# Transposes ahead of the scores in RWKV rounds, inverse copies on ScalarE, and a per-tile MoE combination

## What was changed

There are three parts. In the RWKV rounds the transposes come ahead of the scores, whose two kinds are computed one after the other; the score half that feeds the inverse is copied unmasked by ScalarE, and the others are masked two banks at a time. In all inverses both copies of a transpose (`Tt`, `TT`) go from VectorE to ScalarE. At the end of the MoE, ScalarE and VectorE mix the two gathered rows by their gates, one token tile at a time, TensorE transposes the result, and additions, squares and norm sums also go by token tiles; in layer 0 VectorE splits two weight blocks in full, of which GpSimd did the low parts before.

```diff
-        bank = [ctx.enter_context(nc.psum_tensor(f"bank{i}", [P, T], F32)) for i in range(8)]
+        banks = ctx.enter_context(nc.psum_tensor("banks", [P, 8, T], F32))
+        bank = [banks[:, i, :] for i in range(8)]
...
         def inv_act(act, r, bufs, between=None):
+            for g, (MT, Tt, TT, X, Cm) in enumerate(bufs):
+                act.wait_ge(S(f"inv_turned{g}"), 6 * r + 1)
+                nc.scalar.activation(Tt, bank[2 + g][:, :], ACT.Copy).then_inc(S(f"inv_t{g}"), 1)
             for li in range(1, 7):
                 for g, (MT, Tt, TT, X, Cm) in enumerate(bufs):
...
+                    if li > 1:
+                        act.wait_ge(S(f"inv_turned{g}"), 6 * r + li)
+                        nc.scalar.activation(TT, bank[4 + g][:, :], ACT.Copy).then_inc(S(f"inv_tt{g}"), 1)
...
         def inv_dve(dve, r, bufs, between=None):
...
-                if li > 1:
-                    for g, (MT, Tt, TT, X, Cm) in enumerate(bufs):
-                        dve.wait_ge(S(f"inv_turned{g}"), 5 * r + li - 1)
-                        nc.vector.tensor_copy(TT, bank[4 + g][:, :]).then_inc(S(f"inv_tt{g}"), 1)
...
+        def turned_pe(pe, q):
+            pe.wait_ge(S("b_scaled"), q + 1)
+            for b, src in ((4, proj[:, 24 + q, :]), (5, KM), (0, BM)):
+                for c in range(CH):
+                    mm = nc.tensor.transpose(bank[b][:, c * P:c * P + P], chunks(src)[:, c, :], ident)
+            mm.then_inc(S("b_turned"), 1)
+
+        def score_banks(g, first):
+            return banks[:, first + 4 * g:first + 4 * g + 2, :].rearrange("p b (c x n) -> p (b c) x n", c=2, x=2)
+
         def scores_pe(pe, q):
-            pe.wait_ge(S("b_scaled"), q + 1)
             if q >= 2:
                 pe.wait_ge(S("b_o"), CH * (q - 1))
+            for first, src in ((2, BM), (0, KM)):
+                if src is KM:
+                    pe.wait_ge(S("b_tok"), q + 1)
+                for c in range(CH):
                     for g in range(2):
                         sl = slice(64 * g, 64 * g + 64)
+                        mm = nc.tensor.matmul(score_banks(g, first)[:, c, :, :].rearrange("p x n -> p (x n)"), chunks(src)[sl, c, :],
+                                              KR[q % 3][sl, c, :, :].rearrange("p x n -> p (x n)"), start=True, stop=True)
+                mm.then_inc(S("b_scores"), 1)
+
+        def scores_act(act, q):
+            act.wait_ge(S("b_scores"), 2 * q + 1)
+            for g in range(2):
+                nc.scalar.activation(chunks(b_inv(q)[g][0]), score_banks(g, 2)[:, :, 0, :], ACT.Copy).then_inc(S(f"inv_mt{g}"), 1)
...
         def scores_dve(dve, step, q):
...
+            m_i, m_s = over4(incl), over4(strict)
             for g in range(2):
                 dve.wait_ge(S(f"inv_mt{g}"), 2 + q + 1)
+                nc.vector.tensor_tensor(chunks(b_scores(q, g)[1]), score_banks(g, 2)[:, :, 1, :], m_i, ALU.mult)
+            dve.wait_ge(S("b_scores"), 2 * q + 2)
+            for g in range(2):
+                strict_v, _, with_v = b_scores(q, g)
+                step(nc.vector.tensor_tensor(chunks(strict_v), score_banks(g, 0)[:, :, 0, :], m_s, ALU.mult))
+                if g == 0:
+                    inv_first_dve(dve, 2 + q, b_inv(q), 0)
+                step(nc.vector.tensor_tensor(chunks(with_v), score_banks(g, 0)[:, :, 1, :], m_i, ALU.mult))
+                if g == 0:
+                    inv_first_dve(dve, 2 + q, b_inv(q), 1)
...
 # MoE, VectorE
             if L == 0:
-                split_weights_dve(dve, B_CIN, low=False)
-            for k in range(DT):
-                dve.wait_ge(S("m_back"), DT * L + k + 1)
-                nc.vector.tensor_tensor(xT[:, k, :], xT[:, k, :], bank[k % 7][:, :], ALU.add).then_inc(S("m_added"), 1)
+                split_weights_dve(dve, B_CIN, lows=2)
+            for t in range(CH + 1):
+                if t < CH:
+                    dve.wait_ge(S(f"m_got{t}"), 32 * (L + 1))
+                    dve.wait_ge(S("m_scaled"), CH * L + t + 1)
+                    nc.vector.scalar_tensor_tensor(out=y1[:, t, :], in0=y2[:, t, :], scalar=gate2[:, t:t + 1], in1=y1[:, t, :],
+                                                   op0=ALU.mult, op1=ALU.add).then_inc(S("m_mixed"), 1)
+                if t > 0:
+                    dve.wait_ge(S("m_back"), CH * L + t)
+                    for half in range(2):
+                        dst = back_half(t - 1, half)
+                        nc.vector.tensor_tensor(dst, dst, chunks(back_bank(t - 1, half)[:, :]), ALU.add).then_inc(S("m_added"), 1)
...
 # MoE, ScalarE
+            for t in range(CH):
+                act.wait_ge(S(f"m_got{t}"), 32 * (L + 1))
+                nc.scalar.activation(y1[:, t, :], y1[:, t, :], ACT.Copy, scale=gate1[:, t:t + 1]).then_inc(S("m_scaled"), 1)
+                if t > 1:
+                    back_square_act(act, L, t - 2)
+            for t in (CH - 2, CH - 1):
+                back_square_act(act, L, t)
...
 # MoE, TensorE
-            pe.wait_ge(S("m_got0"), 64 * (L + 1))
-            for k in range(DT - 1):
-                combine(k, (0, 1))
...
+            for t in range(CH):
+                pe.wait_ge(S("m_mixed"), CH * L + t + 1)
+                if t == 3:
+                    pe.wait_ge(S("m_added"), 2 * (CH * L + 1))
+                for k in range(DT):
+                    mm = nc.tensor.transpose(back_bank(t, k // 4)[:, (k % 4) * P:(k % 4) * P + P], y1[:, t, k * P:k * P + P], ident)
+                mm.then_inc(S("m_back"), 1)
+                if t > 0:
+                    back_norm_pe(pe, L, t - 1)
+            back_norm_pe(pe, L, CH - 1)
```

More of the change, by code:

```diff
@@ L220, in project_pe, with split_weights_dve @@
             each_block(pe, first, count, body)
[L224 to L233, removed]
+        def split_weights_dve(dve, first, lows=1):
+            for b in (first, first + 1):
+                high_part(dve, 0, b)
+                if b < first + lows:
+                    dve.wait_ge(S("w_high"), BEFORE[b] + 1)
+                    nc.vector.tensor_tensor(w_lo[b % RING][:, :], ring[:, b % RING, :], w_hi[b % RING][:, :],
+                                            ALU.subtract).then_inc(S("w_split"), 1)
+            dve.wait_ge(S("w_split"), BEFORE[first] + lows)
         def high_part(dve, i, b):
@@ L333, in inv_pe @@
                         for c in range(CH):
-                            mm = nc.tensor.transpose(bank[g][:, c * P:c * P + P], chunks(TT)[:, c, :], ident)
-                        mm.then_inc(S(f"inv_t_ready{g}"), 1)
+                            mm = nc.tensor.transpose(bank[2 + g][:, c * P:c * P + P], chunks(TT)[:, c, :], ident)
+                        mm.then_inc(S(f"inv_turned{g}"), 1)
                         continue
@@ L391, in inv_pool, with inv_first_dve @@
                     nc.gpsimd.tensor_tensor(chunks(Cm), chunks(MT), over4(lvl[li]), ALU.mult).then_inc(S(f"inv_c{g}"), 1)
+        def inv_first_dve(dve, r, bufs, g):
+            MT, Tt, TT, X, Cm = bufs[g]
+            dve.wait_ge(S(f"inv_c{g}"), 7 * r + 1)
+            nc.vector.tensor_tensor(chunks(TT), over4(ident), chunks(Cm), ALU.subtract).then_inc(S(f"inv_tt{g}"), 1)
         def inv_dve(dve, r, bufs, between=None):
-            for g, (MT, Tt, TT, X, Cm) in enumerate(bufs):
[L395 to L399, removed]
             for li in range(1, 7):
-                if li > 1:
-                    for g, (MT, Tt, TT, X, Cm) in enumerate(bufs):
-                        dve.wait_ge(S(f"inv_turned{g}"), 5 * r + li - 1)
-                        nc.vector.tensor_copy(TT, bank[4 + g][:, :]).then_inc(S(f"inv_tt{g}"), 1)
                 if between:
@@ L577, in delta_round_dve @@
             dve.wait_ge(S("a_tok"), 2 * r + 2)
+            for g in range(2):
+                inv_first_dve(dve, r, a_bufs(r), g)
             inv_dve(dve, r, a_bufs(r), between)
@@ L825, in scores_pe @@
         def scores_pe(pe, q):
-            pe.wait_ge(S("b_scaled"), q + 1)
             if q >= 2:
                 pe.wait_ge(S("b_o"), CH * (q - 1))
-            for c in range(CH):
-                o = slice((c % 2) * 256, (c % 2) * 256 + 256)
-                for n, src in enumerate((BM, KM)):
+            for first, src in ((2, BM), (0, KM)):
+                if src is KM:
+                    pe.wait_ge(S("b_tok"), q + 1)
+                for c in range(CH):
                     for g in range(2):
@@ L833, in scores_pe @@
                         sl = slice(64 * g, 64 * g + 64)
[L834 to L841, removed]
@@ L842, in scores_pe @@
-            mm.then_inc(S("b_turned"), 1)
-            pe.wait_ge(S("b_tok"), q + 1)
+                        mm = nc.tensor.matmul(score_banks(g, first)[:, c, :, :].rearrange("p x n -> p (x n)"), chunks(src)[sl, c, :],
[5 more added lines that the diff above has]
+                nc.scalar.activation(chunks(b_inv(q)[g][0]), score_banks(g, 2)[:, :, 0, :], ACT.Copy).then_inc(S(f"inv_mt{g}"), 1)
@@ L845, in scores_dve @@
         def scores_dve(dve, step, q):
```

(56 more changed lines are left out.)

## The computation

```python
for layer in range(DEPTH):                       # DEPTH = 2
    h = rms_norm(x, norm_mix[layer])
    mix = deltanet_rwkv_mixer(h, ...) if layer % 2 == 0 else hgrn2_mixer(h, ...)
    x = x + mix
    x = x + memory_cross_attention(rms_norm(x, ...), rms_norm(mem, ...), ...)
    x = x + hierarchical_moe(rms_norm(x, ...), ...)
return rms_norm(x, norm_final)

# RWKV-7, per head (8 heads of 64), one token after another
sa = einsum('bhvk,bhk->bhv', state, -kk_t)
state = (state * w_t[:, :, None, :] + sa[..., None] * (kk_t * a_t)[:, :, None, :]
         + v_t[..., None] * k_t[:, :, None, :])
o_t = einsum('bhvk,bhk->bhv', state, r_t)

# MoE: top-1 group, top-2 experts in it, gates per token
hid = silu(x @ w1[e]) * (x @ w3[e]) * combine[:, e]      # for every expert e
y = sum over e of hid @ w2[e]
```

## The kernel as it stood

| what | before |
|---|---|
| median of 3 runs | 2136.91 us |
| the profiled execution's own time | 2139.29 us |
| its span in the profile | 2137.3 us |
| PE (TensorE matmul) busy | 1790.4 us, 84% |
| DVE (VectorE) busy | 870.8 us, 41% |
| ACT (ScalarE) busy | 459.7 us, 22% |
| POOL (GpSimd) busy | 519.5 us, 24% |
| mean granted TensorE clock | 0.913 |
| chain that ended last | PE 73%, DVE 15%, ACT 4%, issue 3%, DMA 3%, POOL 2% |

### Profiler output for the unedited kernel

One profiled execution on the slowest core, in us unless ns is written; L12 is line 12 of the kernel. 1 busy time (PEld: TensorE's weight loads), 2 busy tenths in 40 slices (PEclk: granted clock), 3 DMA queues, 4 the chain that ended last, 5 costly groups with the idle time before them and its releaser, 6 DMA issues.

```text
span 2137.3 us, 21396 instructions
## 1 busy us (share of the span) xinstructions
PE 1790.4 (84%) x7980; PEld 1267.7 (59%) x7980; DVE 870.8 (41%) x1427; ACT 459.7 (22%) x817; POOL 519.5 (24%) x334
## 2 busy tenths in 40 slices
PE   6997877668887998794999689977779997949995
PEld 3875666367774587472444468866645775624444
DVE  3177575566653122323222132679941313222222
ACT  2034312512211020311000111444430203110001
POOL 3432122033330023211000344446610242110001
PEclk9998879789997999897999899989989999979998
DMA  4221700000000233005999412210012320079983
GB/s 163 98 97 56 241 1 1 0 1 1 1 1 20 84 132 118 20 1 218 361 363 372 179 42 96 98 39 1 1 34 85 132 104 20 0 264 364 372 315 138
DMA packets 40984, 247.72 MB, mean 116 GB/s; under 512 B 3920, under 2 KB 5968, under 8 KB 23504
## 3 DMA queue, kind: packets, MB, share of 16 engines
q1 hardware_dynamic: 28608, 200.62, 25.6%
q0 software_dynamic: 7696, 29.36, 3.9%
q10 hardware_dynamic: 4608, 16.78, 1.9%
HBM read 206.90 MB, written 39.85 MB: 115 GB/s over the span
## 4 chain that ended last, share of the span: by engine, by line
PE 73%; DVE 15%; ACT 4%; issue 3%; DMA 3%; POOL 2%; DVEq 0%; SPq 0%; ACTq 0%; POOLq 0%
PE bank L1728 10%; PE bank L217 8%; PE bank L273 7%; PE bank L274 7%; PE bank L275 7%; PE bank L1738 5%; PE bank L341 3%; PE bank L176 3%; PE bank L214 3%; DVE work L463 2%; PE bank L1363 2%; PE bank L1778 2%; PE bank L360 2%; PE bank L1745 1%; PE bank L349 1%
## 5 line engine op out<-in xcount | busy, mean ns | idle before, releaser
L273 PE MATMUL bank<-x_hi,w_hi 128*128 128x512 f32 x752 | 303.1, 403 | 21.4 <-DVE w_lo L231 10.2
L274 PE MATMUL bank<-x_lo,w_hi 128*128 128x512 f32 x752 | 297.2, 395 | 0.0
L275 PE MATMUL bank<-x_hi,w_lo 128*128 128x512 f32 x752 | 296.7, 395 | 0.0
L243 POOL TENSOR_TENSOR w_lo<-ring,w_hi 128x2048 fp32r<-128x2048 f32 x44 | 206.2, 4688 | 293.7 <-DVE w_hi L237 293.7
L1728 PE MATMUL bank<-ring,proj 128*128 128x512 f32 x512 | 226.7, 596 | 0.0
L273 PEld LDWEIGHTS bank<-x_hi,w_hi 128*128 128x128 f32 x752 | 144.1, 192 | 61.3 <-issue 19.7
L310 DVE COPY proj<-bank 128x512 f32 (+3 forms) x55 | 33.7, 613 | 348.5 <-PE bank L275 268.2
L259 POOL TENSOR_TENSOR x_lo<-hT,x_hi 128x512 fp32r<-128x512 f32 x48 | 71.1, 1509 | 405.4 <-ACT x_hi L251 305.9
L274 PEld LDWEIGHTS bank<-x_lo,w_hi 128*128 128x128 f32 x752 | 144.2, 192 | 31.4 <-issue 2.1
L275 PEld LDWEIGHTS bank<-x_hi,w_lo 128*128 128x128 f32 x752 | 144.0, 191 | 30.8
L1728 PEld LDWEIGHTS bank<-ring,proj 128*128 128x128 f32 x512 | 95.1, 191 | 109.3 <-issue 107.2
(11 more groups left out here) (397 smaller groups left out, 2908.5 us busy)
## 6 DMA issues: line engine op xcount, KB each, us to landing
ring<-in_wst SPq DMA_DIRECT2D x71, 1024.0 KB, 4.8
ring<-in_moe SPq DMA_DIRECT2D x32, 2048.0 KB, 9.5
ring<-in_moe SPq DMA_DIRECT2D x32, 1024.0 KB, 11.1
proj<-sorted_rows SPq DMA_DIRECT2D x32, 512.0 KB, 4.4
sorted_rows<-proj ACTq DMA_DIRECT2D x32, 512.0 KB, 9.2
sorted_rows<-con POOLq DMA_DIRECT2D x1, 12288.0 KB, 55.1
xT<-in_x SPq DMA_DIRECT2D x1, 2048.0 KB, 9.9
proj<-in_mem SPq DMA_DIRECT2D x2, 1024.0 KB, 5.7
```

The costliest lines, as they stand in the source:

```text
L243: nc.gpsimd.tensor_tensor(w_lo[b % RING][:, :], ring[:, b % RING, :], w_hi[b % RING][:, :], ALU.subtract).then_inc(S("w_split"), 1)
L273: nc.tensor.matmul(bk[:, :], wh[:, t, sl], x_hi[:, t, :], start=(t == 0), stop=False)
L274: nc.tensor.matmul(bk[:, :], wh[:, t, sl], x_lo[:, t, :], start=False, stop=False)
L275: mm = nc.tensor.matmul(bk[:, :], wl[:, t, sl], x_hi[:, t, :], start=False, stop=(t == DT - 1))
```

## A guess before measuring

The prediction costed a serial path stage by stage, with TensorE and its helper engines taking turns. Savings of 32 + 10 + 5 + 18 = 65 us off 2137, taken a little lower, gave 2076 us, range 2056 to 2098.

## On the chip

Run time went down by 2.9%.

| | before | after |
|---|---|---|
| median | 2135.13 us (4 runs, 2131.34 to 2138.41) | 2074.35 us (4 runs, 2068.39 to 2076.87) |
| ratio | 1 | 0.9712, 95% interval 0.9684 to 0.9740 |
| span of the profiled execution | 2137.3 us | 2074.8 us |
| mean granted TensorE clock | 0.913 | 0.919 |

The change takes 60.8 us off the median. From the page of the kernel after: the engines' busy time, and the shares of the chain that ended last.

What follows compares the result with a forecast made beforehand.

Steps and rivals of the forecast that it cites:

- The openings: Start of each RWKV round, first score to first inverse product: 17.9 us falls to about 10, 32 us over four rounds.
- The delta levels: Inverse levels of the delta rounds: about 1 us of TensorE's 1.36 us wait for VectorE goes, 10 us over ten levels.
- The other RWKV levels: Inverse levels of the RWKV rounds, fuller on TensorE: given 5 us.
- The MoE end: First combining product to the norm's logarithm, 23.8 us: work per token tile saves 9 us, twice, 18 us.
- Splitting two weight blocks on VectorE fits in the gather's shadow: MoE end: VectorE's splitting of two weight blocks was claimed to be hidden behind the gather; no time was put on it.
- a little less: Whole kernel: the forecast takes slightly less than the summed saving of 65 us off 2137.
- The strongest way to slower: ScalarE's inverse copies delay second products by 2 us over 36 levels, splits hold back the gather: about 2150 us; slower 0.02.
- The other half of that rival: MoE end: VectorE's weight splits hold back the gather; part of the about 2150 us case, chance of slower 0.02.

## Review

### Why the prediction came out right in the sum and wrong in two of its terms

2076 us was forecast and 2074.35 measured. The main cause of the gain is the new opening of the RWKV rounds: the four openings fall from 74.5 to 42.0 us, over half of the 60.8 us. Of VectorE's sixteen masks and copies between the scores and the inverse three masks are left, and in the second round TensorE's idle gap behind the scores shrank from 7.46 to 1.80 us.

- **The openings, forecast as 18 us down to about 10 in each round: right.** They measured 12.4, 10.1, 9.7 and 9.7 us, 32.5 us less together where 32 was forecast. With the openings changed alone the kernel took 2110.92 us, 24.1 us under the 2135.01 of before (the inverse copies alone gave 19.2 us, with an interval that overlaps). The order of the transposes and a clear queue both count. With the transposes put behind the first scores the kernel took 2090.42 us, 16 us more than the full change. With the openings changed but the inverse copies left on VectorE, the first of these copies stood behind the last masks and the openings took 11.4 to 14.0 us. Which engine makes the unmasked copies matters little: on VectorE, ahead of the masks, the kernel took 2078.44 us. From the traces, what matters is that nothing on the way to the inverse waits in a queue behind masks that are needed only later. Argued, not shown, is how much of it is the copies' place ahead of the masks and how much that six masks of 512 columns took the place of twelve of 256: no run took the two apart.
- **The delta levels, forecast as 1 us less in each of ten: right in mechanism, too small.** A level fell from 6.27 to 4.71 us and the stretch by 17.0 us where 10 was forecast. The whole 1.36 us wait for VectorE went, not a part of it; that and 0.2 us more in each of eight levels is 12.5 us. Up to 3 us of the 17 hang on the clock: of three traces with the old inverse code one had 165.1 us for this stretch in place of 168.2, as the last level of its first round did not run at half clock. The inverse copies moved alone took the same 17 us off this stretch and 19.2 us off the kernel.
- **The other RWKV levels, forecast as 5 us: right.** The stretch lost 37.7 us, 32.5 of it in the openings, so 5.2 elsewhere. It isn't a gain of one part: the new openings alone gave 24.1 us in this stretch, the inverse copies alone 3.2, both together 37.7 (the MoE end is outside it).
- **The MoE end, forecast as 18 us: the step that failed.** It gave 10.5 us in the traces (3.9 in layer 0, 6.7 in layer 1), and changed alone it took 7.8 us off the kernel. Forecast were 15.5 us from the first gather's issue to the last landing, and 9 us of work behind it. In layer 1 the landing was as forecast (14.9 us), but the work behind it took 12.1 us: TensorE ran at a granted clock of 0.50 from 2053 to 2057 us, and the last tile's transposes stood 3.9 us in its queue behind the tiles before. The forecast had added up one tile's instructions as if none waited in a queue; without the 3.9 us they took 8.2 us, close to its 9. TensorE's work also fell less than forecast, from 128 recorded product instructions to 32 transposes, a quarter where the forecast had an eighth. What another order of the sums would give was not tried. In layer 0 the work took 10.9 us, 2.7 of it such a wait, and the landing came at 19.1 us, 3.6 later than forecast, the largest piece of what is missing.
- **"Splitting two weight blocks on VectorE fits in the gather's shadow": wrong.** VectorE's splits stretched GpSimd's first two gather issues to 2.57 and 2.73 us; with the low parts back on GpSimd they took 0.98 and 1.38 us. In this stage that choice is worse for another reason: it then held up VectorE's mix for 9.15 us and the end took 34.0 us instead of 30.0. Either way the two engines get in each other's way. The one run of that choice, 2075.70 us, does not tell the two kernels apart.

The excess of 7 us in the delta rounds and the lack of 7.5 us in the MoE end cancelled, which is why the sum fitted better than its terms. That is luck. So is the rest: "a little less" took 4 us off the sum of 65 without a reason, and the stages that the change does not touch took 2.7 us more.

The strongest way to slower, ScalarE as a new bottleneck in the levels, did not come: in the delta levels TensorE waits for ScalarE only once a round, for 0.17 us in the last level. The other half of that rival, splits that hold back the gather, did come, but small: the last issue of layer 0 started 12.1 us behind the first, 9.7 us before. ScalarE's busy share rose from 22 to 25% only.

### What to carry to other kernels

Where a serial chain starts a stage, ask of each instruction in a busy queue whether the chain needs it, and put the rest behind or on another engine; the 7.46 us idle row of TensorE pointed at it. Parts that clear the same chain can be worth more together (37.7 us) than apart (24.1 and 3.2 us). Price a pipeline of small pieces at the clock that TensorE has there and with its queue in order, not piece by piece. Where a chain runs through VectorE instructions with two inputs in SBUF, look at what GpSimd does at the same time (1.28 us became 9.15 us here).

### What the runs showed of the hardware

- A short wait can cost the clock. With the transposes behind the first scores, TensorE ran at a granted clock of 1.00 up to 450.8 us and then waited 1.94 us for ScalarE; the sixteen score instructions that followed took 3.57 us instead of 2.00, at 0.55. It need not: behind the same wait in the fourth opening they took 2.00 us.
- GpSimd's issue of a gather is slowed by VectorE's work: 2.57 and 2.73 us while VectorE split weights, 0.93 us afterwards. The second of them ended 0.83 us behind VectorE's subtraction of two inputs in SBUF, beside which it had started: nearly as long as a whole issue takes undisturbed.
- A VectorE instruction of 1.28 us, with two inputs in SBUF, took 9.15 us when the low parts of the weights were back on GpSimd: it started 0.9 us into the first of two GpSimd subtractions and ended only after the second.
